# A decoder layer on eight cores: weight chunks of 2 MB fetched by one transfer instead of two

## The edit

Chunk 0 still comes as two transfers of 1 MB, now with two semaphores of its own. Each of the other 18 chunks comes as one transfer of 2 MB, 16 KB per partition, with one semaphore for each ring place. Who used the first half of a chunk now waits for the whole chunk. The function landed gives the count that the semaphore of a ring place must have reached; it counts one less for place 0, since chunk 0 doesn't use that semaphore.

```diff
--- before.py
+++ after.py
@@ -235,6 +235,9 @@
             n = INDEX[KV_ORDER[u // 2]]
             return ring[:, n % RING, UE * (u % 2):UE * (u % 2) + UE]

+        def landed(n):
+            return 16 * (n // RING + (n % RING > 0))
+
         def by_pair(ap):
             return ap.rearrange("p (h t) -> p h t", h=4)

@@ -252,9 +255,11 @@
                         sp.wait_ge(S("lo_pool"), u)
                     else:
                         sp.wait_ge(S("own_done"), OWN_ORDER.index(old) + 1)
-                for i in range(2):
-                    sp.dma_start(ring[:, n % RING, UE * i:UE * i + UE], a["weights"][n, :, UE * i:UE * i + UE]).then_inc(
-                        S("raw%d_%d" % (n % RING, i)), 16)
+                if n == 0:
+                    for i in range(2):
+                        sp.dma_start(ring[:, 0, UE * i:UE * i + UE], a["weights"][0, :, UE * i:UE * i + UE]).then_inc(S("first%d" % i), 16)
+                else:
+                    sp.dma_start(ring[:, n % RING, :], a["weights"][n]).then_inc(S("raw%d" % (n % RING)), 16)

             sp.dma_start(xT[:, 0:4], a["xT"][:, 0:4]).then_inc(S("x_loaded0"), 16)
             sp.dma_start(vec[:], a["vec"]).then_inc(S("vec_loaded"), 16)
@@ -359,7 +364,10 @@

             def hi(u):
                 n = INDEX[KV_ORDER[u // 2]]
-                act.wait_ge(S("raw%d_%d" % (n % RING, u % 2)), 16 * (n // RING + 1))
+                if u == 1:
+                    act.wait_ge(S("first1"), 16)
+                else:
+                    act.wait_ge(S("raw%d" % (n % RING)), landed(n))
                 if u >= 2:
                     act.wait_ge(S("unit_done"), u - 1)
                     act.wait_ge(S("lo_dve"), u - 1)
@@ -382,7 +390,7 @@
                 act.wait_ge(S("x_weighted"), k + 1)
                 A(xhi[:, k, :], xw[:, k, :], ACT.Copy).then_inc(S("x_hi"), 1)

-            act.wait_ge(S("raw0_0"), 16)
+            act.wait_ge(S("first0"), 16)
             for i in range(2):
                 half = slice(UE // 2 * i, UE // 2 * i + UE // 2)
                 A(whi[:, 0, half], raw_unit(0)[:, half], ACT.Copy).then_inc(S("w_hi0"), 1)
@@ -895,8 +903,7 @@
             def own_chunk(name, j=0):

                 o, n = OWN_ORDER.index((name, j)), INDEX[name, j]
-                for i in range(2):
-                    pe.wait_ge(S("raw%d_%d" % (n % RING, i)), 16 * (n // RING + 1))
+                pe.wait_ge(S("raw%d" % (n % RING)), landed(n))
                 if o == 2:
                     pe.wait_ge(S("kv_taken"), 7)
                 if o >= 3:
```

## The computation

```python
h = rms_norm(x, mix_norm_w)
aq, ak, av, mq, mk, mv, mo, mi, mf, ga, gm = split(h @ w_in)
attn = moba_attention(rope(rms_norm(aq)), rope(rms_norm(ak)), av)
hm = sigmoid(mo) * rms_norm(mlstm_chunkwise(conv_silu(mq), conv_silu(mk), mv, mi, mf))
y = sigmoid(ga + b0) * (attn @ w_attn_branch) + sigmoid(gm + b1) * (hm @ w_mlstm_branch)
x = x + y @ w_out
h = rms_norm(x, ffn_norm_w)
q = h @ peer_w_query                      # 8 heads, product keys, top 16 experts a head
expert, g = top16(q, keys_1, keys_2)      # of 16384 experts
x = x + sum(g * gelu(h . w_down[expert]) * w_up[expert])
```

## The kernel as it stood

| quantity | before |
|---|---|
| time, median of 3 runs | 240.95 us (240.23 to 241.06) |
| span of the profiled execution | 237.4 us on the page's core, 235.2 to 237.6 us over the 8 cores |
| own device time of the profiled execution | not recorded apart from the runs above |
| bytes moved by one core | 76.15 MB, mean 321 GB/s |
| busy share of PE, DVE, ACT, POOL | 61%, 60%, 24%, 31% |
| mean granted TensorE clock, median of each die | 0.766 and 0.763 |

### One profiled run, no edit

One profiled execution on the slowest core, in us unless ns is written; L12 is line 12 of the kernel. 1 busy time (PEld: TensorE's weight loads), 2 busy tenths in 40 slices (PEclk: granted clock), 3 DMA queues, 4 the chain that ended last, 5 costly groups with the idle time before them and its releaser, 6 DMA issues.

```text
span 237.4 us, 4481 instructions; the slowest of 8 cores (235.2 to 237.6 us)
## 1 busy us (share of the span) xinstructions
PE 145.3 (61%) x1848; PEld 103.8 (44%) x1848; DVE 142.3 (60%) x343; ACT 56.0 (24%) x108; POOL 72.7 (31%) x62
## 2 busy tenths in 40 slices
PE   0279999689999999978486430165533333323333
PEld 0149999689988989736375410011100000000000
DVE  2365199998459962642119569888664555555543
ACT  3363343523961224250001030311000000000000
POOL 2029470454580000000132771057543536000000
PEclk9997999958999999999979575555555555555555
DMA  6999999999999999999999999999999999999980
GB/s 156 255 338 333 331 334 348 329 358 341 340 342 347 295 313 324 330 362 322 352 334 333 302 326 334 347 329 324 344 351 344 334 342 347 345 335 344 342 298 28
DMA packets 11387, 76.15 MB, mean 321 GB/s; under 512 B 1696, under 2 KB 1856, under 8 KB 2408
## 3 DMA queue, kind: packets, MB, share of 16 engines
q1 hardware_dynamic: 6616, 42.32, 53.3%
q0 software_dynamic: 4752, 33.56, 41.4%
HBM read 75.74 MB, written 0.13 MB: 320 GB/s over the span
## 4 chain that ended last, share of the span: by engine, by line
PE 36%; DMA 31%; DVE 17%; issue 9%; ACT 3%; POOL 1%; SPq 1%; DVEq 0%; ACTq 0%; POOLq 0%
DMA ring<-in_experts,vm 26%; PE kv L874 11%; PE own L922 8%; PE kv L876 5%; DMA ring<-in_weights 5%; PE kv L922 4%; DVE ring L838 3%; DVE mkbuf L559 3%; DVE wlo L477 2%; PE kv L1105 1%; POOL ring L343 1%; ACT whi L388 1%; PE kv L1088 1%; PE misc L968 1%; PE own L930 1%
## 5 line engine op out<-in xcount | busy, mean ns | idle before, releaser
L1105 PE MATMUL kv<-ring,vm 128*32 128x256 f32 x256 | 34.6, 630 | 61.2 <-DVE vm L828 61.2
L838 DVE SCALAR_TENSOR_TENSOR ring<-ring,xT 128x1024 f32<-128x1024 f32 x32 | 39.2, 1225 | 23.9 <-DMA ring<-in_experts,vm 23.8
L343 POOL DMA_INDIRECT ring<-in_experts,vm x31 | 34.5, 1112 | 42.6 <-PE kv L1105 30.7
L1105 PEld LDWEIGHTS kv<-ring,vm 128*32 128x32 f32 x256 | 7.4, 140 | 87.8 <-issue 87.8
L293 POOL TENSOR_TENSOR wlo<-ring,whi 128x704 fp32r<-128x704 f32 x8 | 19.2, 2400 | 30.7 <-ACT whi L367 16.0
L465 ACT ACTIVATE vm<-vm 128x1 f32<-128x1 f32 x32 | 6.5, 204 | 75.3 <-DVE ring L838 75.3
L922 PE MATMUL own<-ring,hbuf 128*32 128x128 f32 x512 | 17.2, 292 | 4.3 <-issue 4.3
L477 DVE TENSOR_TENSOR wlo<-ring,whi 128x1344 fp32r<-128x1344 f32 x8 | 14.9, 1861 | 6.8 <-ACT whi L367 4.3
L828 DVE TENSOR_SCALAR vm<-con,vm 128x32 f32<-128x32 f32 x32 | 12.5, 391 | 8.7 <-ACT vm L465 8.7
L922 PEld LDWEIGHTS own<-ring,hbuf 128*32 128x32 f32 x512 | 15.0, 117 | 5.6 <-issue 5.1
L329 POOL TENSOR_TENSOR xT<-hbuf,rb 128x256 f32<-128x256 f32 x4 | 2.8, 726 | 47.5 <-DVEq L734 47.5
(11 more groups left out here) (225 smaller groups left out, 236.4 us busy)
## 6 DMA issues: line engine op xcount, KB each, us to landing
ring<-in_weights SPq DMA_DIRECT2D x38, 1024.0 KB, 19.7
xT<-in_xT SPq DMA_DIRECT2D x2, 512.0 KB, 6.0
mkbuf<-in_keysT SPq DMA_DIRECT2D x1, 1024.0 KB, 23.1
ring<-in_experts,vm POOLq DMA_INDIRECT x33, 27.6
out<-nat SPq DMA_DIRECT2D x1, 128.0 KB, 1.7
angles<-in_angles SPq DMA_DIRECT2D x2, 32.0 KB, 19.4
con<-in_con SPq DMA_DIRECT2D x1, 56.0 KB, 18.7
vec<-in_vec SPq DMA_DIRECT2D x1, 39.0 KB, 3.7
```

The costliest lines, as they stand in the source:

```text
L343: P.indirect_dma_start(gring[:, slot, :], None, a["experts"], bass.IndirectOffsetOnAxis(ap=expert[:, grp, k:k + 1], axis=0)).then_inc(S("r ...
L838: V.scalar_tensor_tensor(out=down, in0=down, scalar=1.0, in1=xrep, op0=ALU.mult, op1=ALU.mult, accum_out=dots[:, i:i + 1]).then_inc(S("dot ...
L1105: last = mm(acc[OWN * j:OWN * j + OWN, :], spread[:, i % 2, :], gring[:, slot, at:at + D // GH], start=False, stop=i == GATHERS - 1)
```

## On the chip

The edit cost 0.82% of the run time.

| quantity | before | after |
|---|---|---|
| time, median of 6 runs each | 241.00 us (240.23 to 241.73) | 242.89 us (242.07 to 243.76) |
| ratio, 95% interval | | 1.0082 (1.0053 to 1.0110) |
| spans of the 8 cores, mean | 236.8 us | 239.4 us |
| profiled execution: own time, span | not recorded, 237.4 us | 243.18 us, 241.2 us |
| bytes moved by one core | 76.15 MB, mean 321 GB/s | 76.15 MB, mean 316 GB/s |

The account below looks back on a forecast made before the run. The prediction took transfers to bound the kernel throughout: coarser arrival about nothing, saved issues off the path, only the rate left, with no measurable change. From 241.00 us before it forecast 240.3 us, range 237.3 to 242.4.

Parts of the forecast that it names:

- What bounds the kernel: From first microseconds to end: transfers bound it, DMA share 0.99 to 1.00 at 333 to 341 GB/s in three stretches.
- A cheaper rate for larger pieces: Rival for faster, both queues: about 66 ns a packet, 9.5 us less, about 231.5 us; faster by over 0.5%: 0.31.
- The coarser arrival costs about nothing: Joined weight chunks: first half counts about 3.1 us later; only mk, mv, ak, av units used halves singly; no cost.
- what is left is the rate: 36 MB of joined weights, 113 us at 335 GB/s: shared bandwidth, no measurable change; half a per cent is 0.5 us.
- weights end a wait in only two places: Chain of waits: 10.65 us for the unchanged first chunk, 24.37 us from 105.29 us for the last, already awaited whole.
- 3.1 us for a late half: Joined chunks: first half waits for the second, 1 MB later, about 1.05 MB / 335 GB/s = 3.1 us.
- Uneven shares of the 16 engines: Rival for slower: 16 KB pieces served 2% worse, 2.3 us, so 243.2 us; slower by over 0.5%: 0.19.

## Review

### Why the prediction was wrong

Measured were 242.89 us, ratio 1.0082 (1.0053 to 1.0110), where 240.3 us and no measurable change were forecast, with 242.4 us as the upper end.

**The main cause.** The joined transfers cost the time, and in full only where the change also makes one piece of compute late. The third chunk (mv) is used in two halves, and ScalarE may now split its first half only when all 2 MB have landed. On one chip, where the kernel before took 243.88 us, the full change took 245.19 us. With this late wait kept and all joins taken back, the kernel took 243.98 us: the loss was gone, so the joins made 1.2 us of the 1.3 us given the late wait. With the joins kept and only mv fetched in halves again, so that the wait was early, 244.36 us were left: given the joins, the wait made 0.8 us. This second part is less firm, since the ratios, 1.0053 (1.0022 to 1.0085) and 1.0019 (1.0000 to 1.0038), have overlapping intervals. With the late wait in place, joining only the first eight chunks or only the last ten cost 0.30% and 0.39%, both 0.73%, which fits a loss that grows with the number of joined chunks. The loss shows as idle transfers where the weights end and the gathers, the fetches of the experts' rows, begin: at 124 to 140 us the 16 DMA engines were busy for a share of 0.93 to 0.95 in all three profiles of the full change, 0.98 in the kernel before and 0.98 to 0.99 with the late wait alone. A second place, at 76 to 92 us in the middle of the weights, stood out in the first comparison (0.95 where it was 0.99); in the two later profiles of the full change it was 0.98, no lower than with the late wait alone (0.99 and 0.98).

**What bounds the kernel: right.** The transfers are busy nearly all the time, and the loss came as idle or slower transfers: in the first comparison 0.7 us more of idle DMA at 76 to 92 us, 0.8 us more at 124 to 140 us, and 1.2 us of longer packet time for the weights.

**A cheaper rate for larger pieces: rightly doubted.** The prediction gave a rival, 66 ns of fixed cost per packet and 9.5 us to gain, and believed little of it. A 16 KB piece takes 618 to 655 ns in the median where an 8 KB piece takes 309 ns: no fixed cost shows. The Trainium skill, "HBM Reference", section "Specifications (TRN2)", gives each core of a pair a share of about 358 GB/s when both stream; the stages of the kernel before, at 333 to 341 GB/s, stay 5 to 7% below that and agree with a shared limit, though no run here had one core alone.

**"The coarser arrival costs about nothing", so "what is left is the rate": this step failed.** The prediction put the wait for whole chunks at nothing and let the change act only through the rate of transfers that never idle. The runs showed the reverse. While the queue is full the rate did not change: 379.8 ns per 8 KB before and 380.5 ns after at 45 to 75 us. What changed is that transfers idle, at the places and by the shares given above, and the coarser arrival takes part in it: mv in halves alone brought the time from 245.19 down to 244.36 us. The prediction had read from the chain of waits that weights end a wait in only two places, neither of which the change could make later. But the chain shows what was late in the kernel before. A transfer that arrives just in time isn't in it, and the change moved such a transfer. The timeline had the sign: in the kernel before ScalarE split mv's first half at 26.10 us and then waited 1.39 us for the second half until 29.41 us. A wait for both therefore had to put the first split near 29.4 us, 3.3 us later; it came 3.8 us later, at 29.94 us. The prediction's 3.1 us for a late half was about right; its error was that nothing would follow from it. Taken by itself, without larger transfers, nothing measurable does: the late wait alone gave ratios of 0.9998 and 1.0010.

**A late unit costs by what it holds.** The delay reached the later halves of chunks and from there the ring places: an issue at 78.56 us moved to 82.10 us. Whether that costs depends on how much is still queued. With the late wait alone and the smaller pieces the same issue came just as late (82.2 and 82.5 us, 82.1 us in the changed kernel, means of eight cores), and it cost nothing. With ScalarE held back further, to 32 to 34 us, it cost 1.27%, with a DMA share of 0.87 at 76 to 92 us. So there is slack in front of the loss. How much of it the change's delay leaves is not measured; with the late wait alone the share at 76 to 92 us was still 0.99 and 0.98.

**"Uneven shares of the 16 engines", named as the strongest way to slower: the number was near by luck.** It was priced as pieces served at a rate 2% lower, 243.2 us. No such rate shows. The weights' packets took 1.1% longer over the whole (389.4 against 385.3 ns per 8 KB), but not while the queue was full; and on one chip the kernel with joined pieces and mv in halves took 392.5 ns per 8 KB, the same as the smaller pieces of the kernel with the late wait alone. What is right about the idea is that the larger pieces go with a wider spread, the time from the first to the last of the 16 engines to land its share of one transfer. At 45 to 75 us it was 3.2 to 3.8 us in all kernels whose chunks were in halves there and 4.1 to 4.8 us where they were joined. At 115 to 138 us, all with the late wait, it was 3.1 to 3.2 us with halves (2.3 us with ScalarE held back further) and 4.0 to 4.6 us with joined chunks. The consumer waits for the last engine while the first ones may have nothing left to do. Where only the later ten chunks were joined, the DMA share at 124 to 140 us was 0.97 in place of 0.98 to 0.99; where only the first eight were, it was the share at 76 to 92 us that fell, to 0.97; both are single profiles. The Trainium skill, "DMA: Bandwidth & Descriptors", section "Two DMAs through the same engine are not ordered", says that nothing orders DMAs across the 16 engines; that they land their shares of one transfer 2 to 6 us apart here agrees.

**What stays open.** That the wider spread causes the idle time is argued and not shown: no run changed the spread alone. It doesn't order the kernels by itself either, since the kernel before has 4.3 us at 115 to 138 us and a share of 0.98, the changed one 4.0 to 4.5 us and 0.93 to 0.95. What goes with the idle time where the gathers begin is how early the first engine is through with the last chunk, measured against the first packet of the first gather: 0.9 to 1.2 us before it in the changed kernel, 0.6 us before to 0.3 us behind it in every kernel with a share of 0.97 or more. The time of the first gather thus counts beside the spread, and no run moved it alone. Why larger pieces spread the engines was not tried. With the joins kept and mv in halves the engines idled most where the gathers begin (shares of 0.91 and 0.93, 2.8 and 2.9 us before the first gather), and yet little time was lost, 0.13% and 0.19%; why isn't settled, and with intervals that reach 1.0042 it isn't shown either that the two parts of the change do more than add up. The kernels whose queue never ran short with joined chunks had the widest spread near the end, 5.7 us, and the one that ran shortest had 2.3 us; running dry seems to bring the engines together again, which would make the two losses partly replace each other.

### What to carry to other kernels

Before two transfers are joined, look up in the timeline when each half is first used and when the second half lands: a use that falls before that landing moves to it, whether or not the chain of waits names the transfer. In a kernel whose transfers are never idle, price a late use by the buffer that it frees late and by what is still queued then. Where the next transfers are issued only shortly before the queue ends, ask when the first of the 16 engines runs out, and not only when the last one lands. The Trainium skill, "DMA: Bandwidth & Descriptors", section "Rules for kernel authors", advises at least 1 MiB per DMA and to coalesce small ones; here both forms met that, and from 1 MB to 2 MB nothing was gained and 0.5 to 0.8% was lost.

### What was not expected of the hardware

- The 16 engines of one core end the same weight transfer 3.4 us apart at 22 to 45 us and 4.3 us apart at 115 to 138 us in the kernel before. With joined chunks and a queue that never ran short it was 5.7 us at 115 to 138 us, in two profiles.
- Packets get longer around a short queue: in the kernel with ScalarE held back furthest an 8 KB weight packet took 438 ns in the mean of those issued at 85 to 95 us, beside 390 ns at 45 to 75 us, although the DMA had more idle time there. With ScalarE held back less it was 408 and 402 ns, and 398 ns in the kernel before, in a comparison whose packets are some 2% shorter.
- Comparisons differ: the kernel before took 241.0 us in the first and 243.9 to 244.1 us on the three chips of the experiments, so times are only compared within one.
